# Two 64-column strips, one a head, in the prompt attention of a hybrid decoder layer

## The edit

The logits of head e go to partitions 64e to 64e+63 directly, from a stationary tile of 64 columns without zeros. Each weighing is done by two products for each row tile, one a head, each with 64 stationary columns and a result in its own 64 partitions: mLSTM with 128 moving columns instead of 256, fox with 64 instead of 128. `q_mem` shrinks to 64 columns a head, is not zeroed any more, and is filled by one copy instead of four; the results of both heads lie under each other and are evicted by one VectorE instruction instead of two. (Line offsets of the diff are those of the file.)

```diff
-        q_mem = sb("q_mem", [P, HM, P])
+        q_mem = sb("q_mem", [P, HM, OWN])
...
-            for ap in (q_fox[:, :, :], q_new[:, :, :], q_mem[:, :, :], q_mem_new[:, :, :], ca[:, :], s_wT):
+            for ap in (q_fox[:, :, :], q_new[:, :, :], q_mem_new[:, :, :], ca[:, :], s_wT):
                 p.memset(ap, 0.0).then_inc(S["zeroed"], 1)
...
-                    for h in range(HM):
-                        a.copy(q_mem[:, h, (h % 2) * OWN:(h % 2 + 1) * OWN], tq[:, h, 0:OWN])
+                    a.copy(q_mem[:, :, :], tq[:, :, 0:OWN])
...
             def prompt_out(p):
-                v.tensor_scalar(h_num[0:OWN, p, :], PS[0:OWN, 6, 0:DM], den[0:OWN, p, 2:3], None, ALU.mult)
-                v.tensor_scalar(h_num[OWN:P, p, :], PS[OWN:P, 6, DM:2 * DM], den[OWN:P, p, 2:3], None, ALU.mult)\
+                v.tensor_scalar(h_num[:, p, :], PS[:, 6, 0:DM], den[:, p, 2:3], None, ALU.mult)\
                     .then_inc(S["o_evac"], 1)
...
             def fox_out(j):
-                for e in range(2):
-                    rows, cols = slice(e * DF, (e + 1) * DF), slice(e * OWN, (e + 1) * OWN)
-                    last = v.tensor_copy(mixT[rows, HM + j, 0:OWN], PS[rows, weigh_bank(n), cols])
-                last.then_inc(S["o_evac"], 1)
+                v.tensor_copy(mixT[:, HM + j, 0:OWN], PS[:, weigh_bank(n), 0:OWN]).then_inc(S["o_evac"], 1)
...
             def prompt_logits(p):
                 for g in range(2):
                     t = slice(g * HALF, (g + 1) * HALF)
                     for e in range(2):
-                        mm(PS[:, g, 0:HALF], q_mem[:, 2 * p + e, :], kmT[:, 2 * p + e, t], start=(e == 0), stop=(e == 1))
+                        mm(PS[e * OWN:(e + 1) * OWN, g, 0:HALF], q_mem[:, 2 * p + e, :], kmT[:, 2 * p + e, t], start=True,
+                           stop=True)
...
-            def weigh(n, values, width):
+            def weigh(n, values):
                 for i in range(NTILE):
                     r = slice(0, TILE_ROWS[i])
-                    weights, vals = pT[n][r, i, :], values[r, i, width]
-                    st, mv = (weights, vals) if n < NP else (vals, weights)
-                    last = mm(PS[:, weigh_bank(n), 0:mv.shape[-1]], st, mv, start=(i == 0), stop=(i == NTILE - 1))
+                    for e in range(2):
+                        weights = pT[n][r, i, e * OWN:(e + 1) * OWN]
+                        if n < NP:
+                            st, mv = weights, values[r, i, (2 * n + e) * DM:(2 * n + e + 1) * DM]
+                        else:
+                            st, mv = values[r, i, (2 * (n - NP) + e) * DF:(2 * (n - NP) + e + 1) * DF], weights
+                        last = mm(PS[e * OWN:(e + 1) * OWN, weigh_bank(n), 0:mv.shape[-1]], st, mv, start=(i == 0),
+                                  stop=(i == NTILE - 1))
                 last.then_inc(S["o_done"], 1)
```

More of the change, by code:

```diff
@@ L583, in _ @@
                 if u == SPLIT + 1:
-                    act.wait_ge(S["zeroed"], 7)
+                    act.wait_ge(S["zeroed"], 6)
                     act.wait_ge(S["sq_used"], KT)
@@ L847, in key_rows @@
                 step(v.tensor_tensor(m_top[:, :], m_top[:, :], m_prev[:, :], ALU.max))
-                dve.wait_ge(S["zeroed"], 7)
+                dve.wait_ge(S["zeroed"], 6)
                 step(v.tensor_tensor(m_t[:, :], bm2[:, 0:MY], m_top[:, :], ALU.add))
@@ L1530, in beside_fox_values @@
                 if (i, q) == (2, 0):
-                    weigh(0, vm, slice(0, 2 * DM))
+                    weigh(0, vm)
                 if (i, q) == (2, 1):
@@ L1534, in beside_fox_values @@
                 if (i, q) == (2, 2):
-                    weigh(1, vm, slice(2 * DM, 4 * DM))
+                    weigh(1, vm)
                 if (i, q) == (2, 3):
@@ L1587, in _ @@
             for j in range(NJ):
-                weigh(NP + j, vf, slice(j * P, (j + 1) * P))
+                weigh(NP + j, vf)
             pe.wait_ge(S["o_new"], 1)
```

## The program it belongs to

```python
# mLSTM, a head h: q, k, v (S, 128)
S = einsum('bthd,bshd->bhts', q, k) * exp(D - m_t)          # logits, weighed by the gates
num = einsum('bhts,bshv->bhtv', S, v)                        # first weighing (state is zero for the prompt)
den = sum(S, axis=-1)
h = num / maximum(abs(den), exp(-m_t))
# fox, a head h: q, k, v (S, 64)
p = softmax(where(mask, q @ k^T + bias, -inf))
o = einsum('bhqk,bkhd->bqhd', p, v)                          # second weighing
```

## Where the time went without the edit

| | before |
|---|---|
| median of 3 runs | 358.66 us |
| the profiled execution's own time | 357.94 us |
| its span (slowest core) | 356.1 us |
| spans of the 8 cores | 346.9 to 356.1 us |
| PE / DVE / ACT / POOL busy | 90% / 58% / 48% / 23% |
| DMA | 76.17 MB, 214 GB/s over the span |

### Profiler output for the unedited kernel

One profiled execution on the slowest core, in us unless ns is written; L12 is line 12 of the kernel. 1 busy time (PEld: TensorE's weight loads), 2 busy tenths in 40 slices (PEclk: granted clock), 3 DMA queues, 4 the chain that ended last, 5 costly groups with the idle time before them and its releaser, 6 DMA issues.

```text
span 356.1 us, 4902 instructions; the slowest of 8 cores (346.9 to 356.1 us)
## 1 busy us (share of the span) xinstructions
PE 322.1 (90%) x1893; PEld 218.3 (61%) x1893; DVE 207.2 (58%) x348; ACT 170.9 (48%) x248; POOL 80.3 (23%) x86
## 2 busy tenths in 40 slices
PE   0599899999979999999999989996999999999881
PEld 0586578878867777765667654763655555555450
DVE  0447946499805202282524135567798878887873
ACT  1677656625403241242201043256877767776753
POOL 3200844556650000004535355200000000000000
PEclk9999999999998999999999998998999999999997
DMA  6976999666693200046444354899999999999911
GB/s 131 308 273 194 301 298 343 235 203 177 192 330 135 61 0 0 2 143 205 120 125 118 96 151 87 212 324 301 340 346 341 326 306 333 351 339 329 370 76 33
DMA packets 22739, 76.17 MB, mean 214 GB/s; under 512 B 3385, under 2 KB 4185, under 8 KB 22708
## 3 DMA queue, kind: packets, MB, share of 16 engines
q1 hardware_dynamic: 16620, 58.03, 50.3%
q0 software_dynamic: 5568, 17.56, 16.5%
q10 hardware_dynamic: 528, 0.26, 0.2%
HBM read 74.66 MB, written 1.18 MB: 213 GB/s over the span
## 4 chain that ended last, share of the span: by engine, by line
PE 58%; DMA 22%; DVE 8%; ACT 6%; issue 2%; another core or an unknown queue 1%; SPq 1%; DVEq 0%; ACTq 0%
DMA arena<-in_w_ff 19%; PE PS L1177 15%; PE PS L1178 13%; PE PS L1179 13%; DVE w_lo L739 6%; ACT w_hi L502 3%; PE PS L1270 2%; PE PS L1367 2%; DMA arena<-in_x 2%; PE PS L1200 2%; PE PS L1439 1%; DMA arena<-in_V,row_of 1%; PE PS L1428 1%; PE PS L1354 1%
## 5 line engine op out<-in xcount | busy, mean ns | idle before, releaser
L739 DVE TENSOR_TENSOR w_lo<-arena,w_hi 128x1024 fp32r<-128x1024 f32 x103 | 124.0, 1222 | 43.2 <-ACT w_hi L502 36.1
L502 ACT CAST w_hi<-arena 128x1024 fp32r<-128x1024 f32 x103 | 106.1, 1048 | 39.3 <-DMA arena<-in_w_ff 15.2
L1177 PE MATMUL PS<-h_hi,w_hi 128*128 128x260 f32 (+1 forms) x144 | 44.4, 308 | 12.9 <-DVE w_lo L739 12.7
L477 POOL DMA_INDIRECT arena<-in_V,row_of x32 | 31.3, 977 | 90.5 <-PE PS L1367 85.2
L462 POOL DMA_INDIRECT arena<-in_K,row_of x32 | 39.7, 1240 | 41.6 <-PE PS L1270 18.2
L1177 PE MATMUL PS<-w_hi,xn_hi 128*72 128x512 f32 x104 | 42.8, 411 | 4.0 <-DVE xn_lo L1141 2.1
L1177 PE MATMUL PS<-w_hi,h_hi 128*128 128x512 f32 (+2 forms) x104 | 44.3, 426 | 1.7 <-DVE w_lo L739 1.7
L1178 PE MATMUL PS<-h_lo,w_hi 128*128 128x260 f32 (+1 forms) x144 | 42.1, 292 | 2.0 <-issue 2.0
L1179 PE MATMUL PS<-h_hi,w_lo 128*128 128x260 f32 (+1 forms) x144 | 41.9, 291 | 0.0
L1178 PE MATMUL PS<-w_lo,xn_hi 128*72 128x512 f32 x104 | 41.5, 399 | 0.0
L1179 PE MATMUL PS<-w_hi,xn_lo 128*72 128x512 f32 x104 | 41.4, 399 | 0.0
(11 more groups left out here) (288 smaller groups left out, 396.2 us busy)
## 6 DMA issues: line engine op xcount, KB each, us to landing
arena<-in_w_ff SPq DMA_DIRECT2D x66, 512.0 KB, 18.6
arena<-in_w_mix SPq DMA_DIRECT2D x37, 512.0 KB, 9.8
arena<-in_x SPq DMA_DIRECT2D x4, 520.0 KB, 10.4
arena<-in_K,row_of POOLq DMA_INDIRECT x32
arena<-in_V,row_of POOLq DMA_INDIRECT x32
arena<-in_x_own SPq DMA_DIRECT2D x1, 288.0 KB
arena<-in_gain_row SPq DMA_DIRECT2D x1, 288.0 KB
o_y<-arena SPq DMA_DIRECT2D x2, 144.0 KB
```

Source lines behind the costliest of these rows:

```text
L477: p.indirect_dma_start(v_ring[g % VALUE_SLOTS], None, A["V"], bass.IndirectOffsetOnAxis(ap=row_of[:, PAGES - 1 - g:PAGES - g], axis=0))\
L502: a.copy(w_hi[u % SPLIT], raw[RAW_SLOT[u]]).then_inc(S["wh_ready"], 1)
L739: v.tensor_tensor(w_lo[u % SPLIT], raw[RAW_SLOT[u]], w_hi[u % SPLIT].bitcast(F32), ALU.subtract)\
L1177: mm(out, st_hi, mv_hi, start=first, stop=False)
```

## Timing with the edit

The edit saved 0.86% of the run time.

The median of 20 runs is 355.38 us (353.29 to 358.55), against 358.96 us for 20 runs of the kernel before (356.96 to 365.11). The ratio is 0.9914, with a 95% interval of 0.9890 to 0.9937: 0.86% faster, or 3.1 us (0.0086 x 358.96), with 2.3 to 3.9 us by the interval. Ratios here compare fast runs alone, which are all 20 of the kernel after but only 6 of 12 of the kernel with just the fox weighings put back, so for that one the median of all its runs is given too. The profiled execution has a span of 354.8 us. Its slowest core is core 7, that of before was core 3, and cores begin the attention at different times. So I compare how long blocks and stretches last, not the hour at which they come.

The account below looks back on a forecast made before the run. TensorE was taken to set the pace until a cached-value transfer, then the FFN weight stream. Logits 1.9, mLSTM weighings 1.5, fox nothing and copies at most 0.2 were put together as 3.5 us off 358.7: 355.3 us, range 352.9 to 358.6.

Parts of the forecast that it names:

- the strips overlap: On TensorE, two 64-column strips run side by side, as four-strip records lasting 279 ns cost 44 ns each.
- The strongest contrary case of the prediction: On TensorE, strips do not overlap: logits stay, mLSTM and fox records cost 0.5 and 2 us more; 361 us.
- the logits: Logits records on TensorE: two strips at once halve 3.8 us, saving 1.9 us.
- the mLSTM weighings: Both mLSTM weighings on TensorE: 20 half-width records each, 1.6 us instead of 2.36; 1.5 us saved in both.
- The fox weighings: Fox weighings on TensorE: 80 records at 39 to 76 ns, 3.1 to 6.1 us instead of 6.1.
- what is saved before the last page of cached values comes through: TensorE savings before 219 us start the FFN weight stream earlier and so should reach the end.
- the fox saving counts for nothing: Fox weighings come after the last value page, so their saving was counted as nothing, with only a small chance to come through.
- Copies, evictions and the memset: One ScalarE copy for four, fewer VectorE evictions and one memset fewer: 0.2 us at most, estimated.

## Looking back

### Why the prediction was right

The main cause: the two 64-column strips of a pair of heads run side by side on TensorE, which takes 3.4 us out of the mLSTM logits and weighings, and those lie on the path that sets when the FFN weights' stream can start: measured from the first logits record, the first FFN weights land 3.6 us earlier (median of the cores, 110.55 to 106.91 us). 3.1 us reach the end by the ratio (0.9914, 0.9890 to 0.9937, that is 2.3 to 3.9 us). With the mLSTM part alone put back the kernel took as long as before (1.0011, 0.9977 to 1.0046).

**That the strips overlap** was taken from the four-strip products of the cached values, where a record lasted 279 ns but cost 44. It holds. The single starts in the trace after show it: in an mLSTM weighing two records start within 7 ns of each other and the next two 108 ns later; in the full-width weighing of before one record of twice the moving columns started every 215 ns. The Trainium skill's page "TensorEngine Tiling (Array Packing)", section Key Properties, has different tiles execute weight loads and matmuls in parallel; the trace agrees, the loads too start in pairs 6 to 7 ns apart. With the same records in the order of one head after the other, a weighing took 2.76 us instead of 1.39 and the ratio went back to 0.9981 (0.9945 to 1.0016). The strongest contrary case of the prediction, that the two passes of a product and their loads would keep the strips apart (361 us), therefore didn't come.

**The size of the terms.** For the logits I had halved all of 3.8 us and got 1.9; the two blocks saved 1.45. The four pairs of a block start 270, 219 and 219 ns after one another; the first, longer step and the tail of the last pair are not halved. For the mLSTM weighings 1.5 was predicted and 1.94 measured: I had taken a two-strip record at twice the 39 ns of a four-strip one, 79 ns, and it cost 1.39 / 20 = 70 ns. The two errors cancel, 3.4 together both in the prediction and in the trace. The fox weighings, given a wide range (3.1 to 6.1 us), came to 3.58.

**That what is saved before the last page of cached values comes through.** By the 20 runs it does, nearly whole: 3.1 us of 3.4, though the interval begins at 2.3. From the first logits record to the fox weighings the median core takes 3.5 us less, but to the end only 2.0 us less in the two profiled executions (227.2 to 225.2 us), because the stretch from the fox weighings to the end grew from 131.5 to 133.5 us at the median. The last FFN weights land 2.3 us earlier, the first ones 3.6: the stream itself took longer, and why stays open. The slowest core gained only 2.3 us up to the fox weighings (98.26 to 95.94 us). A lower clock isn't the difference, as both slowest cores had it there (0.93 from 200 to 226 us in both); the last page's arrival after its issue accounts for 0.6 us (5.38 for 4.77), the rest is open.

**That the fox saving counts for nothing.** Right in size, though it rested on the order of the chain alone. The fox weighings became 2.5 us shorter, while from their start to the end the slowest core took 131.0 us before and 131.2 us after. With the strips kept in the fox weighings alone and the mLSTM part put back, nothing was gained (1.0011, 0.9977 to 1.0046, which leaves them 0.8 us at most). With each fox weighing made twice, 3.5 us more, the ratio was 0.9927 (0.9889 to 0.9966), not to be told from 0.9914. With them at full width again it was 0.9905 (0.9859 to 0.9951), which is weaker evidence, as the median of all twelve runs of that kernel is 0.997 of before. In these last two the chain of waits of the slowest core runs through the fox weighings, so there is little slack beyond.

**Copies, evictions and the memset** had been given 0.2 us at most. In the kernel with the strips one head after the other all of them are still saved, and the blocks on TensorE alone give its ratio (0.9982 by the sum, 0.9981 measured). The interval is 1.3 us to either side, so that agrees with 0.2 us or nothing but doesn't measure it.

The predicted time was 355.3 us and the median is 355.38; the ratio says 3.1 us where 3.5 was forecast, so the near equality of the medians is partly luck.

### What to carry to other kernels

Two fp32 products of 64 stationary columns with outputs in partitions 0 to 63 and 64 to 127 cost about as much as one, if they are issued in turn; look for products padded with zeros, or whose result is half thrown away, and check in the trace whether busy time over count falls below a record's duration. Count such a saving only as far as it lies ahead of the point where the next stage waits for something else: here 3.4 us before the last transfer were worth 3.1 (2.3 to 3.9), and 2.5 us behind it nothing that could be measured. To compare two executions whose slowest core isn't the same one, measure each stretch on all eight cores and take the median: the stretch behind the saving looked unchanged on the slowest cores (131.0 and 131.2 us) and was 2.0 us longer at the median.

### What the runs showed of the hardware

**Look-ahead across strips.** With four logits records of one strip ahead of four of the other, the eight took 1.03 us, just as when they alternated, and began in pairs 13 ns apart instead of 7. In the weighings of that kernel, where nothing overlapped, two records of one strip never began so close (108 ns at least), so I take each pair to be one record of either strip. So records of the second strip start ahead of earlier ones of the first. The Trainium skill's page "TensorE: Matmul & The Clock Gate", section The mechanism, has matmuls start strictly in program order; by that the eight would have taken 1.5 to 1.75 us, an estimate from seven or eight steps of the 219 ns at which such records follow each other (1.75 us is the full-width block of before). The measurement decides.

**The change to the 64-row tile and back.** In the weighing, one head's ten records before the other's ten, nothing overlapped: its records start one by one, 108 to 114 ns apart but for the changes of tile. Its tiles have 72, 128 and 64 rows. From a 128-row tile to the 64-row one, or from there back to 72 rows, the next start comes 199 to 203 ns after the last, and the step behind that is 160 ns; from 72 to 128 rows it is 109 ns, no gap at all. The full-width weighing of before has the gap too (309 ns instead of 215). In the fox weighings with one head after the other the steps are 148 to 152 ns instead of 58. A weighing with one head after the other has two such changes more, so about 0.3 us of its 1.37 us more are theirs (an estimate: twice 95 and 51 ns); the rest is the lost overlap. Each head ends with the 64-row tile, so I take this change to be the barrier that the second head's records can't pass; a kernel that tells it from a mere limit of the look-ahead wasn't tried. "TensorEngine Tiling (Array Packing)" of the Trainium skill, Key Properties, says that a change of tiling mode drains the engine, with which these gaps agree if the 64-row tile counts as another mode than those of 72 and 128 rows.

**The clock.** In the kernel that finishes one head before the other, core 3 had TensorE busy for 2.87 of 4.70 us while it waited for the last page; in the fox weighings behind that it was granted 0.53, most of them at 1.2 instead of 2.4 GHz, and they took 11.2 us instead of 6.95. In the table by stretch (stretch, us, PE, PEld, DVE, ACT and POOL busy, granted clock, DMA share, GB/s):

```profile
220.00:224.70 4.70, 2.87 (x35) 1.62 (x35) 3.72 (x9) 3.01 (x6) 2.63 (x5) 1.00 0.77 175
224.70:236.00 11.30, 11.30 (x86) 9.44 (x82) 1.05 (x5) 0.00 (x0) 0.00 (x0) 0.53 0.90 231
```

The kernels before and after have such a stretch too, behind TensorE's wait near 210 us. Before:

```profile
210.00:214.00 4.00, 1.93 (x15) 0.83 (x14) 2.65 (x11) 1.04 (x1) 1.16 (x2) 1.00 0.52 153
214.00:218.00 4.00, 3.66 (x27) 1.88 (x27) 1.51 (x3) 0.64 (x2) 1.91 (x2) 0.73 0.24 66
```

After:

```profile
210.00:214.00 4.00, 1.87 (x22) 1.10 (x23) 3.24 (x11) 1.04 (x3) 0.60 (x2) 0.83 0.19 70
214.00:218.00 4.00, 4.00 (x20) 1.98 (x21) 0.39 (x1) 1.05 (x1) 2.09 (x3) 0.75 0.31 72
```

In both it comes with a wait that the change doesn't touch, and in the profiled executions it struck the slowest core of each of the two kernels.
